# Convolution taps read from PSUM, and the next unit's prefetch in the down-projection

## What was changed

The ScalarE copy of the up-projected block from PSUM to SBUF is gone. The two VectorE taps read PSUM directly and leave out the first one or two columns; the halo's part of these columns is made by two small GpSimd multiplies ahead of the taps and two small GpSimd additions behind them. The halo for the next unit is copied from PSUM by ScalarE. All readers of a PSUM bank in the convolution also write a name "rd_ps...", so that they follow each other. phase1_tile for the next unit moves from the up-projection's k = 1, 3, 5, 7 to the down-projection's pieces 0 to 3.

```diff
+            ctmp = sb("ctmp", [128, 16], F32)
...
-                            s0 = par * 10 + gv * 3
-                            us = AR[:, s0 * 256:s0 * 256 + 2 + T]
-                            ures = arr(s0, 3)
                             c0_ = par * 10 + 6 + gv * 2
                             cc = ar_f32(c0_, 512)
                             cres = arr(c0_, 2)
-                            SC.op("pool", lambda e, us=us, ch=ch: e.tensor_copy(out=us[:, 0:2], in_=halo[:, :, ch]),
-                                  reads=["halo"], writes=ures)
-                            SC.op("act", lambda e, us=us, bank=bank: e.activation(out=us[:, 2:2 + T], in_=PS[bank][:, 0:T], func=AF.Copy),
-                                  reads=[PSn[bank]], writes=ures)
+                            tq = 4 * (2 * par + gv)
+                            tres = "ctmp%d" % (2 * par + gv)
+                            SC.op("pool", lambda e, ch=ch, tq=tq: e.tensor_scalar_mul(out=ctmp[:, tq:tq + 2], in0=halo[:, :, ch], scalar1=cw[:, 0, ch:ch + 1]),
+                                  reads=["halo", "cw"], writes=[tres])
+                            SC.op("pool", lambda e, ch=ch, tq=tq: e.tensor_scalar_mul(out=ctmp[:, tq + 2:tq + 3], in0=halo[:, 1, ch:ch + 1], scalar1=cw[:, 1, ch:ch + 1]),
+                                  reads=["halo", "cw"], writes=[tres])
                             SC.op("act", lambda e, cc=cc, bank=bank, ch=ch: e.activation(
                                 out=cc[:, 0:T], in_=PS[bank][:, 0:T], func=AF.Identity, scale=cw[:, 2, ch:ch + 1], bias=cb[:, ch:ch + 1]),
-                                reads=[PSn[bank], "cw", "cb"], writes=cres)
-                            SC.op("pool", lambda e, us=us, ch=ch: e.tensor_copy(out=halo[:, :, ch], in_=us[:, T:T + 2]),
-                                  reads=ures, writes=["halo"])
-                            SC.op("dve", lambda e, us=us, cc=cc, ch=ch: e.scalar_tensor_tensor(
-                                out=cc[:, 0:T], in0=us[:, 1:1 + T], scalar=cw[:, 1, ch:ch + 1], in1=cc[:, 0:T],
-                                op0=ALU.mult, op1=ALU.add), reads=ures + cres + ["cw"], writes=cres)
-                            SC.op("dve", lambda e, us=us, cc=cc, ch=ch: e.scalar_tensor_tensor(
-                                out=cc[:, 0:T], in0=us[:, 0:T], scalar=cw[:, 0, ch:ch + 1], in1=cc[:, 0:T],
-                                op0=ALU.mult, op1=ALU.add), reads=ures + cres + ["cw"], writes=cres)
+                                reads=[PSn[bank], "cw", "cb"], writes=cres + ["rd_" + PSn[bank]])
+                            SC.op("act", lambda e, bank=bank, ch=ch: e.activation(out=halo[:, :, ch], in_=PS[bank][:, T - 2:T], func=AF.Copy),
+                                  reads=[PSn[bank], tres], writes=["halo", "rd_" + PSn[bank]])
+                            SC.op("dve", lambda e, cc=cc, ch=ch, bank=bank: e.scalar_tensor_tensor(
+                                out=cc[:, 1:T], in0=PS[bank][:, 0:T - 1], scalar=cw[:, 1, ch:ch + 1], in1=cc[:, 1:T],
+                                op0=ALU.mult, op1=ALU.add), reads=[PSn[bank]] + cres + ["cw"], writes=cres + ["rd_" + PSn[bank]])
+                            SC.op("dve", lambda e, cc=cc, ch=ch, bank=bank: e.scalar_tensor_tensor(
+                                out=cc[:, 2:T], in0=PS[bank][:, 0:T - 2], scalar=cw[:, 0, ch:ch + 1], in1=cc[:, 2:T],
+                                op0=ALU.mult, op1=ALU.add), reads=[PSn[bank]] + cres + ["cw"], writes=cres + ["rd_" + PSn[bank]])
+                            SC.op("pool", lambda e, cc=cc, tq=tq: e.tensor_tensor(out=cc[:, 0:2], in0=cc[:, 0:2], in1=ctmp[:, tq:tq + 2], op=ALU.add),
+                                  reads=cres + [tres], writes=cres)
+                            SC.op("pool", lambda e, cc=cc, tq=tq: e.tensor_tensor(out=cc[:, 0:1], in0=cc[:, 0:1], in1=ctmp[:, tq + 2:tq + 3], op=ALU.add),
+                                  reads=cres + [tres], writes=cres)
...
                     wdone()
-                    if nextU is not None and k in (1, 3, 5, 7) and (k // 2) < len(nextU.tiles):
-                        phase1_tile(nextU, k // 2)
...
                         wdone()
+                        pi_ = hf * 3 + jp
+                        if nextU is not None and pi_ < len(nextU.tiles):
+                            phase1_tile(nextU, pi_)
```

## The program it belongs to

```python
h2 = rms_norm(x, ffn_norm_w)
u = jnp.einsum('bsd,df->bsf', h2, w_up)              # D = 1024 -> 2 * 2816
padded = jnp.concatenate([conv_prev, u], axis=1)     # two earlier rows in front
c = conv_b
for i in range(CONV_WIDTH):                          # 3 taps over the tokens
    c = c + padded[:, i:i + s] * conv_w[i]
gate, val = jnp.split(c, 2, axis=-1)
x = x + jnp.einsum('bsf,fd->bsd', jax.nn.silu(gate) * val, w_down)
new_conv = padded[:, -(CONV_WIDTH - 1):]
```

## Where the time went without the edit

| what | before |
|---|---|
| time, median of 3 runs | 10783.63 us (10541.94 to 10793.38) |
| time of the profiled execution | 10541.94 us |
| its span, slowest core | 10540.6 us (others from 10500.4) |
| busy share PE / DVE / ACT / POOL | 62% / 31% / 46% / 24% |
| chain that ended last, by engine | PE 35%, ACT 22%, DVE 16%, DMA 12%, issue 8%, POOL 7% |
| convolution's ACT passes over 512 columns, L806 and L808, mean | 575 ns, 751 ns |
| convolution's DVE tap L813, mean | 719 ns |
| gate product on POOL, L822, mean | 1202 ns |

### One profiled run, no edit

One profiled execution on the slowest core, in us unless ns is written; L12 is line 12 of the kernel. 1 busy time (PEld: TensorE's weight loads), 2 busy tenths in 40 slices (PEclk: granted clock), 3 DMA queues, 4 the chain that ended last, 5 costly groups with the idle time before them and its releaser, 6 DMA issues.

```text
span 10540.6 us, 94996 instructions; the slowest of 8 cores (10500.4 to 10540.6 us)
## 1 busy us (share of the span) xinstructions
PE 6517.4 (62%) x30413; PEld 2982.6 (28%) x30413; DVE 3305.5 (31%) x4675; ACT 4891.8 (46%) x9603; POOL 2580.8 (24%) x4041
## 2 busy tenths in 40 slices
PE   0000676776776576767767676767766766767755
PEld 0000332332423232423323232424223333324223
DVE  0000333333233433233333333232333333332332
ACT  0000335474563435463763454564743354655734
POOL 1000222232242213142331222231421222321412
PEclk9999788888888687888887787888887778878875
DMA  3223130302103121203012221213022303012042
GB/s 76 80 70 109 54 122 19 122 1 90 51 23 118 48 92 46 95 19 122 1 48 92 75 66 69 72 38 102 1 80 72 120 17 117 16 64 76 13 136 90
DMA packets 230723, 716.65 MB, mean 68 GB/s; under 512 B 89090, under 2 KB 113338, under 8 KB 172622
## 3 DMA queue, kind: packets, MB, share of 16 engines
q1 hardware_dynamic: 200366, 609.70, 17.5%
q0 software_dynamic: 29856, 100.88, 2.9%
HBM read 583.19 MB, written 127.31 MB: 67 GB/s over the span
## 4 chain that ended last, share of the span: by engine, by line
PE 35%; ACT 22%; DVE 16%; DMA 12%; issue 8%; POOL 7%; SPq 0%; ACTq 0%; DVEq 0%; POOLq 0%
PE psa L840 6%; ACT AR L688 5%; PE psa L795 5%; ACT AR L690 5%; PE psa L508 4%; DVE AR L635 4%; POOL gT L822 3%; DVE AR L816 3%; DVE AR L813 3%; ACT AR L716 3%; PE psa L526 3%; PE psa L766 3%; ACT AR L808 3%; PE psa L609 2%; PE psa L614 2%
## 5 line engine op out<-in xcount | busy, mean ns | idle before, releaser
L795 PE MATMUL psa<-hT,wb 128*128 128x512 bf16 (+1 forms) x5984 | 1456.4, 408 | 127.7 <-ACT AR L808 108.2
L714 POOL TENSOR_TENSOR AR<-AR 128x512 bf16<-128x512 bf16 (+4 forms) x1280 | 1233.7, 964 | 1073.2 <-PE psa L710 452.9
L481 PE MATMUL psa<-cstb,hb 128*128 128x128 bf16 (+1 forms) x1040 | 119.0, 285 | 1966.7 <-DVE hb L478 1966.7
L718 DVE TENSOR_TENSOR AR<-AR 128x512 bf16<-128x512 f32 (+4 forms) x1416 | 811.0, 573 | 1569.8 <-ACT AR L716 694.6
L806 ACT ACTIVATE AR<-psa 128x512 f32<-128x512 f32 (+1 forms) x748 | 430.1, 575 | 1112.4 <-POOL AR L804 563.8
L813 DVE SCALAR_TENSOR_TENSOR AR<-AR,cw 128x512 f32<-128x512 f32 (+1 forms) x748 | 537.7, 719 | 1221.7 <-ACT AR L808 1221.7
L795 PEld LDWEIGHTS psa<-hT,wb 128*128 128x128 bf16 x5984 | 611.7, 108 | 944.9 <-issue 269.3
L598 ACT ACTIVATE AR<-psa,cbias 128x512 bf16<-128x512 f32 (+1 forms) x1220 | 738.0, 642 | 231.1 <-PE psa L588 140.4
L725 PE MATMUL psa<-AR,Vs 128*64 128x512 bf16 (+4 forms) x1416 | 554.5, 392 | 432.8 <-DVE AR L718 426.1
L690 ACT ACTIVATE AR<-AR 128x512 bf16<-128x512 f32 (+4 forms) x1416 | 755.9, 534 | 124.7 <-ACT AR L688 3.7
L688 ACT ACTIVATE AR<-psa 128x512 f32<-128x512 f32 (+4 forms) x1416 | 702.5, 496 | 192.6 <-PE psa L684 128.2
(11 more groups left out here) (143 smaller groups left out, 8886.2 us busy)
## 6 DMA issues: line engine op xcount, KB each, us to landing
wb<-wsc SPq DMA_DIRECT2D x425, 1024.0 KB, 5.0
xs_stage<-xp SPq DMA_DIRECT2D x64, 512.0 KB, 5.7
xt<-xp SPq DMA_DIRECT2D x64, 512.0 KB, 5.9
yp<-xt POOLq DMA_DIRECT2D x64, 512.0 KB, 3.9
wsc<-wb SPq DMA_DIRECT2D x25, 1024.0 KB, 4.5
pdk<-stg POOLq DMA_DIRECT2D x64, 256.0 KB, 3.2
pdv<-stg POOLq DMA_DIRECT2D x64, 256.0 KB, 2.9
psk<-stg POOLq DMA_DIRECT2D x64, 256.0 KB, 3.9
```

Of the source, the lines that this page charges most:

```text
L714: SC.op("pool", lambda e: e.tensor_tensor(out=Lsum[0:ksz, c0:T], in0=Lsum[0:ksz, c0:T], in1=Lp[0:ksz, c0:T], op=ALU.add), reads=arr(20, 1) ...
L718: SC.op("dve", lambda e: e.tensor_tensor(out=Wt[0:ksz, c0:T], in0=Et[0:ksz, c0:T], in1=Xt[0:ksz, c0:T], op=ALU.mult), reads=arr(eb, 2) + a ...
L795: SC.op("pe", lambda e, c=c, bank=bank, gv=gv: e.matmul(PS[bank][:, 0:T], lhsT=wb[w][:, c, gv * 256 + s_ * 128: gv * 256 + (s_ + 1) * 128] ...
```

## Measured

Change in run time: +9.1%.

| what | before | after |
|---|---|---|
| time, median | 10611.81 us (14 runs, 10536.74 to 10796.3) | 11573.16 us (12 runs, 11479.06 to 11691.62) |
| ratio after / before | | 1.0905, 95% interval 1.0859 to 1.0952 |
| time of the profiled execution | 10541.94 us | 11498.76 us |

The kernel became 9% slower. The ratio leaves out runs in which the cores of one die had a lower clock; the medians contain them, so the profiled executions are the better pair for reading stages: they differ by 957 us.

A forecast was written before the change was run, and what follows sets the result against it. A serial loop through GpSimd's order bounds the up-projection, TensorE the down-projection. -30 + 20 + 58 = 48 us for each of 15 units, less for two others, about 730 us on 10541.94 us: 11250 us, between 10920 and 11560.

The forecast's parts named there:

- the loop stays closed: Up-projection: new multiplies still stand behind GpSimd's product, the value's behind the gate's halo additions; taps wait for the halo's activation.
- the 30 us a unit: Up-projection: each prefetch tile costs 7.6 us there, 30 us a unit, which the change takes out.
- the trifles: Convolution loop: added small instructions, about 2.3 us for about 1.5 us; 0.8 to 0.9 us more a step, 20 us over 22.
- the exposed tile: Down-projection: TensorE waits for the tile's load and transposes it, 12.4 us, four times, 50 us a unit.
- the clock: Down-projection: after each exposed tile TensorE comes back at a low clock, some 2 us each time.
- time given back by a quieter DMA: Whole kernel: the quieter DMA gives back a little of the about 730 us; no size given.
- The sum: Whole kernel: -30 + 20 + 58 = 48 us for each of 15 units, less for the other two, about 730 us.
- the two other units: Units besides the 15: each grows by less than 48 us; no separate size given.

## Review

### Why the prediction was right on the direction and too low on the size

**The main cause.** The change put work into two places where engines that work in order wait for each other. First, one step of the convolution (gate and value of one channel block) went from 5.80 to 7.55 us, 22 x 1.75 = 38 us a unit, since the small multiplies for the halo (the two columns carried over from the tokens before) stand in GpSimd's order behind its product of gate and value (gT), and the VectorE taps wait for them. With the new convolution alone the kernel took 1.0471 times the time before; with the whole change and the same multiplies put one step ahead in GpSimd's order, the step was 3.68 us and the kernel took 10127.76 us instead of 11498.76. Second, the prefetch makes TensorE wait 9.3 to 10.4 us for each of four tiles in the down-projection, since the tile's load stands on SyncE behind a weight load that waits for TensorE. With the move alone the kernel took 1.0399 times the time before; with the whole change and only the tile's load issued ahead of the matmuls of its weight piece, the waits were 0 to 2.15 us and the time 10858.91 us. Alone the two parts cost 4.7% and 4.0% beside the 9.05% of both; their intervals (1.0339 to 1.0603 and 1.0288 to 1.0510) overlap, so neither is shown to be the larger.

**Right: the loop stays closed.** The prediction said that removing a full ScalarE pass buys nothing, since product, multiplies, halo activation, taps and halo additions follow one another. The trace shows that chain link by link, and with only the multiplies moved the step fell from 7.55 to 3.68 us. Right too was the 30 us a unit that the prefetch cost in the convolution: with the move alone the up-projection gave back 29.8 us.

**Wrong: the size of the trifles.** The step that failed is the price of the instructions that the change adds to the loop: eight small GpSimd instructions and two small activations at "some 0.2 us each with the hop", about 2.3 us a step, read off a copy of 2 columns that took 0.18 us. Measured in the changed kernel between the product, the two pairs of taps and the next product, they take 0.98 + 0.43 + 0.99 + 0.54 = 2.94 us a step. From one multiply to the next, or on to the activation, it takes 0.38 to 0.39 us; the first addition starts 0.27 us before the second, and the activation 0.21 us before the tap. A multiply with a scalar per partition is busy 0.29 us, not 0.18. Before, this part took 1.52 us, from the halo copy at 5464.30 us to the first tap, close to the 1.5 us of the prediction (timeline of the kernel before, columns as above):

```profile
...
5465.82 0.75 DVE L813 SCALAR_TENSOR_TENSOR AR<-AR,cw 128x512 f32<-128x512 f32 x1 [2.81 <-ACT AR L808]
...
5468.89 1.26 POOL L822 TENSOR_TENSOR gT<-AR 128x512 bf16<-128x512 f32 x1 [2.26 <-DVE AR L816]
...
```

These rows show a second thing that the prediction left out. The four taps stood back to back, 3.07 us up to the product; in the changed kernel GpSimd's additions part the taps of the gate from those of the value, and each pair takes 1.68 us with its hand-off to GpSimd, 3.36 us a step. So a step grew by 1.75 us and not by 0.8 to 0.9, and the up-projection went from 163 to 170 us where the prediction's terms made it 10 us shorter.

**Right in mechanism, a little too high: the exposed tile.** Wait and transposes were put at 12.4 us a tile with 2 us of low clock behind each, 58 us a unit; the down-projection grew by 49.6 us. The waits add up to 38.4 us, the transposes to 3.5, a wait for VectorE's residual additions behind the third tile to 1.45, and the low clock to 6.5 us, 49.9 us together. The landing took 5.6 us instead of the 6.7 us that the up-projection showed in one unit; over all 64 loads the page has a median of 5.7 us before and 5.6 us after, so the 6.7 us was that unit's own. The tiles after the first found the activation table in place: 8.7 us from issue to transpose, against 9.85 us for the first.

**Right: the clock, though not at every tile.** One piece behind a wait of 10.40 us in the changed kernel, its first and its second part, and the same piece with the loads ahead, where TensorE had not stood still (windows; columns: stretch, length, busy us and instructions of PE, PEld, DVE, ACT, POOL, granted clock, DMA share, GB/s):

```profile
...
6003.40:6008.00 4.60, 4.60 (x13) 1.68 (x12) 0.69 (x1) 0.00 (x0) 0.00 (x0) 0.51 0.00 0
6008.10:6012.70 4.60, 4.60 (x22) 1.86 (x20) 0.00 (x0) 0.00 (x0) 0.00 (x0) 1.00 0.00 0
...
5706.60:5713.60 7.00, 7.00 (x35) 3.03 (x32) 0.69 (x1) 1.13 (x3) 0.00 (x0) 1.00 0.61 225
...
```

The granted clock of 0.51 is TensorE's lower level, 1.2 GHz, and 1.00 the upper, 2.4 GHz. The eight transposes behind a wait take 1.03 us and at the upper level 0.61 us. The piece of 32 matmuls took 9.29 us behind the first wait and 7.07 us at the upper level; behind the third it took 9.23 us, so each lost 2.2 us, as predicted. The pieces behind the second and the fourth wait lost 1.1 and 1.0 us (6.42 us against 5.34, 13.25 against 12.25). The stage's granted clock was 0.75, and 0.93 with the loads ahead. The Trainium skill, "TensorE: Matmul & The Clock Gate", section "HAM oscillation — how this bites in real kernels", describes this pattern: bursts of matmuls with a DMA wait between them start cold every time. This trace agrees, at 0.75 against 0.93.

**Not borne out: time given back by a quieter DMA.** The input projection behind the stage took 65.4 us against 65 in this unit.

**The sum, and some luck.** For a full prompt unit the prediction added -30 + 20 + 58 = 48 us, against 56.6 us in the unit shown: 17 us too little in the up-projection, 8 us too much in the down-projection. The two errors have opposite signs, and it is luck that they partly cancel: the forecast of 11250 us with 10920 to 11560 us thus held the profiled 11498.76 us near its top, and the median of 11573.16 us lies just above it. The prediction also left only some 10 us for the two other units (730 less 15 x 48). They grew by some 45 us (the last prompt unit, which prefetches one tile: up-projection 139.4 to 170.0 us, down-projection counted to its last matmul 40.5 to 54.6) and some 42 us (the unit of 16 sample tokens: up-projection 50.9 to 98.6 us, down-projection 26.8 to 20.9). The up-projection of the 16 tokens, before and after (windows, columns as above):

```profile
...
10454.10:10505.00 50.90, 15.36 (x353) 12.25 (x353) 20.65 (x88) 23.18 (x111) 20.20 (x109) 0.50 0.58 206
...
11369.20:11467.80 98.60, 15.43 (x353) 12.80 (x354) 20.42 (x88) 23.37 (x111) 45.89 (x196) 0.50 0.35 128
...
```

No prefetch leaves this stage, its blocks have 16 columns instead of 512, and each of its 22 steps still grew by 2.2 us: the small instructions and hand-offs do not get cheaper with fewer columns.

### What to carry to other kernels

Before taking work off a busy engine, follow one step of the loop from a row to the same row of the next step: if another engine's program order closes the loop, small instructions added to that order can cost more than a full pass removed elsewhere saves, and putting the same instructions one step earlier can be worth far more than either. A prefetch is hidden only if its load is issued early enough: look at what stands before it on the issuing queue and at what that waits for. For small instructions, read the distance between two starts of the same kind, operands included, not the busy time of the nearest small copy.

### What the runs showed of the hardware that was not expected

- A tap over 511 columns took 0.75 us with its input in PSUM, as it took 0.75 us over 512 columns with it in SBUF: the source made no difference here.
- A GpSimd multiply of 2 columns by a per-partition scalar took 288 ns and an addition of 2 columns 195 ns (means of 748); ScalarE's copy of 2 columns out of PSUM took 175 ns. The Trainium skill, "ScalarE: Activation LUTs", section "What ACT_TABLE_LOAD costs", gives 186 ns and 0.833 ns a column for an activation without pointer operands, an estimate of 188 ns for it; the measured figure is 13 ns under that.
- The same prefetch tile cost 7.6 us in a loop with steps of 5.80 us and 5.5 us in one with steps of 7.54 us, so the gains of removing it and of changing the loop do not simply add.
